# A second phase table in a buffer of its own, made before the back rotations, and a weight ring of three slots

### What does this kernel compute?

```python
for l in range(2):
    proj = rmsnorm(x, g_mix[l]) @ w_in[l] + b_in[l]
    q, k, v, fz, u, cz, gz = split(proj)
    att = fox_attention(q, k, v, log_sigmoid(fz))
    # s5: 16 groups x 64 complex states
    a_bar = exp(lam * dt); b_bar = (a_bar - 1) / lam * b
    xs = scan(a_bar, u @ b_bar)            # x[t] = a_bar * x[t-1] + bu[t]
    ssm = glu(gelu(real(xs @ c) + d * u))
    conv = silu(layernorm(depthwise_conv31(glu(cz))))
    merged = g0 * (att @ w_att) + g1 * (ssm @ w_ssm) + g2 * (conv @ w_conv)
    x = x + merged @ w_o[l]
    x = x + (swiglu(rmsnorm(x)) if l == 0 else moe_top2_of_8(rmsnorm(x)))
return rmsnorm(x, g_final)
```

### What does the change do?

The second half's table gets 2 x 4 x 256 floats per partition, taken from the fourth slot of the ring. GpSimd makes both tables in one loop and turns all four pairs back in a second one; its waits before the second table go away. The ring of mixers and dense layer has three slots; the ring of the experts keeps its seven.

```diff
--- before.py
+++ after.py
@@ -24,7 +24,7 @@
 ROUND_MAGIC = 12582912.0
 
 UNIT = 2048
-TRUNK_RING = 4
+TRUNK_RING = 3
 TRUNK_SPLIT = 3
 UNIT_RING = 7
 SPLIT_RING = 3
@@ -67,7 +67,7 @@
 
 
 
-        WEIGHTS = (TRUNK_RING + TRUNK_SPLIT) * UNIT
+        WEIGHTS = (TRUNK_RING + TRUNK_SPLIT) * UNIT + 2 * HJ * T
         arena = sb("arena", [P, WEIGHTS + KT * T + 48 * T])
         raw = arena[:, 0:TRUNK_RING * UNIT].rearrange("p (r n) -> p r n", n=UNIT)
         raw_hi = over("raw_hi", [P, TRUNK_SPLIT, UNIT], F32R, "arena", 4 * TRUNK_RING * UNIT)
@@ -80,7 +80,8 @@
         MIX_ONLY = at
         gates = arena[:, at:at + 24 * T].rearrange("p (n t) -> p n t", t=T)
         at += 24 * T
-        phase = arena[:, at:at + 2 * HJ * T].rearrange("p (c j t) -> p c j t", c=2, t=T)
+        phases = tuple(arena[:, b:b + 2 * HJ * T].rearrange("p (c j t) -> p c j t", c=2, t=T)
+                       for b in (at, WEIGHTS - 2 * HJ * T))
         at += 2 * HJ * T
         state = arena[:, at:at + 2 * HJ * T].rearrange("p (c j t) -> p c j t", c=2, t=T)
         at += 2 * HJ * T
@@ -472,10 +473,7 @@
 
                     if l and half == 0:
                         pool.wait_ge(S_["dve_bu"], l * PER["dve_bu"])
-                    if half:
-                        pool.wait_ge(S_["dve_bu"], l * PER["dve_bu"] + 2)
-                        pool.wait_ge(S_["pool_back"], l * PER["pool_back"] + 2)
-                    cs, sn = phase[:, 0], phase[:, 1]
+                    cs, sn = phases[half][:, 0], phases[half][:, 1]
                     link(pool.memset(cs[:, :, 0:1], 1.0))
                     link(pool.memset(sn[:, :, 0:1], 0.0))
                     w, n = 1, 0
@@ -500,11 +498,12 @@
                     if half == 0:
                         spread_matrices(1)
 
+                for half in range(2):
                     for q in range(2):
                         pair = 2 * half + q
                         pool.wait_ge(S_["dve_scan"], l * PER["dve_scan"] + pair + 1)
                         y_re, y_im = (state[:, c, 2 * q:2 * q + 2] for c in range(2))
-                        c_, s_ = (phase[:, c, 2 * q:2 * q + 2] for c in range(2))
+                        c_, s_ = (phases[half][:, c, 2 * q:2 * q + 2] for c in range(2))
                         ta, tb = back_tmp[:, 0], back_tmp[:, 1]
                         link(pool.tensor_tensor(ta, y_im, s_, ALU.mult))
                         link(pool.tensor_tensor(tb, y_re, s_, ALU.mult))
```

### Where does the old version spend its time?

How to read it: one execution, slowest core, us unless ns; L and a number is a source line. 1 busy time by engine, 2 the same in 40 slices (tenths; PEclk the granted TensorE clock), 3 DMA queues, 4 the chain that set the end, 5 groups by cost and what they waited for, 6 DMA issues and landing times.

```text
span 1824.8 us, 24043 instructions
## 1 busy us (share of the span) xinstructions
PE 1677.5 (92%) x9072; PEld 1449.9 (79%) x9072; DVE 1374.6 (75%) x1188; ACT 1045.2 (57%) x897; POOL 244.2 (13%) x314
## 2 busy tenths in 40 slices
PE   6978898999899769699999999999999999999996
PEld 6967787999799768578788788788787787787884
DVE  6596865454458696588888789789789788788885
ACT  6442234433454133377677677677677676776774
POOL 2957300000264730000000000000000000000000
PEclk9989899999899889899999999999999999999998
DMA  7432243555353224589989899799799799799892
GB/s 202 139 116 70 83 151 128 187 189 186 130 177 124 70 81 140 200 296 373 332 319 383 291 366 373 273 376 371 276 376 370 281 371 360 272 374 342 318 382 85
DMA packets 236370, 453.25 MB, mean 248 GB/s; under 512 B 12827, under 2 KB 86843, under 8 KB 236299
## 3 DMA queue, kind: packets, MB, share of 16 engines
q1 hardware_dynamic: 235557, 451.51, 69.5%
q0 software_dynamic: 464, 0.69, 0.2%
q10 hardware_dynamic: 277, 0.08, 0.0%
HBM read 451.20 MB, written 1.05 MB: 248 GB/s over the span
## 4 chain that ended last, share of the span: by engine, by line
PE 73%; DVE 11%; POOL 7%; ACT 4%; issue 4%; DMA 1%; SPq 0%; ACTq 0%; DVEq 0%; POOLq 0%
PE bank L1248 22%; PE bank L1250 21%; PE bank L1249 21%; PE bank L1244 6%; PE bank L1568 2%; ACT unit_hi L726 2%; DVE conv_acc L961 1%; DVE arena L916 1%; PE bank L1522 1%; DVE raw_lo L811 1%; DVE unit_lo L1086 1%; POOL arena L489 1%; POOL arena L493 1%; DVE probs L939 1%; POOL arena L491 1%
## 5 line engine op out<-in xcount | busy, mean ns | idle before, releaser
L1086 DVE TENSOR_TENSOR unit_lo<-arena,unit_hi 128x2048 fp32r<-128x2048 f32 x336 | 765.5, 2290 | 143.8 <-ACT unit_hi L726 143.0
L726 ACT ACTIVATE unit_hi<-arena 128x2048 fp32r<-128x2048 f32 x336 | 643.1, 1919 | 217.2 <-PE bank L1250 217.2
L1248 PE MATMUL bank<-unit_hi,picked_hi 128*128 128x512 f32 x896 | 357.3, 399 | 7.5 <-DVE unit_lo L1086 5.2
L1250 PE MATMUL bank<-unit_hi,picked_lo 128*128 128x512 f32 x896 | 349.5, 390 | 0.0
L1249 PE MATMUL bank<-unit_lo,picked_hi 128*128 128x512 f32 x896 | 349.0, 390 | 0.0
L1248 PE MATMUL bank<-hT_hi,raw_hi 128*128 128x256 f32 x960 | 283.9, 296 | 59.2 <-DVE raw_lo L811 36.0
L1249 PE MATMUL bank<-hT_lo,raw_hi 128*128 128x256 f32 x960 | 280.4, 292 | 0.0
L1250 PE MATMUL bank<-hT_hi,raw_lo 128*128 128x256 f32 x960 | 279.9, 292 | 0.0
L811 DVE TENSOR_TENSOR raw_lo<-arena,raw_hi 128x2048 fp32r<-128x2048 f32 x83 | 191.7, 2314 | 102.7 <-ACT raw_hi L557 101.5
L1248 PEld LDWEIGHTS bank<-hT_hi,raw_hi 128*128 128x128 f32 x960 | 193.5, 202 | 63.4 <-issue 38.9
L1248 PEld LDWEIGHTS bank<-unit_hi,picked_hi 128*128 128x128 f32 x896 | 168.3, 188 | 45.4 <-DVE unit_lo L1086 8.1
(11 more groups left out here) (303 smaller groups left out, 1857.3 us busy)
## 6 DMA issues: line engine op xcount, KB each, us to landing
arena<-in_moe_w_gate SPq DMA_DIRECT2D x112, 1024.0 KB, 6.6
arena<-in_moe_w_up SPq DMA_DIRECT2D x112, 1024.0 KB, 6.9
arena<-in_moe_w_down SPq DMA_DIRECT2D x112, 1024.0 KB, 6.3
arena<-in_w_in SPq DMA_DIRECT2D x42, 1024.0 KB, 4.9
arena<-in_ffn_w_gate SPq DMA_DIRECT2D x11, 1024.0 KB, 5.1
arena<-in_ffn_w_up SPq DMA_DIRECT2D x11, 1024.0 KB, 5.1
arena<-in_ffn_w_down SPq DMA_DIRECT2D x11, 1024.0 KB, 4.9
arena<-in_w_o SPq DMA_DIRECT2D x8, 1024.0 KB, 4.9
```

What stands on the lines that cost most here:

```text
L726: act.activation(unit_hi[:, q], unit_raw[:, r], ACT.Copy).then_inc(g["split_hi"], 1)
L1086: dve.tensor_tensor(unit_lo[:, q], unit_raw[:, r], unit_hi[:, q].bitcast(F32), ALU.subtract).then_inc(g["split_lo"], 1)
L1248: pe.matmul(o, lhs_hi, rhs_hi, start=first, stop=False)
L1250: return pe.matmul(o, lhs_lo, rhs_hi, start=False, stop=last)
```

### How long did it take before?

| what | value |
|---|---|
| device time, three runs | 1825.84, 1827.37, 1828.16 us |
| profiled execution: span on its page (its device time is among or near the three, not listed apart) | 1824.8 us |
| TensorE busy | 1677.5 us, 92% |
| VectorE busy | 1374.6 us, 75% |
| GpSimd busy | 244.2 us, 13% |
| chain that ended last, by engine | PE 73%, DVE 11%, POOL 7%, ACT 4%, issue 4%, DMA 1% |
| ScalarE's copy of a unit (L557), mean | 1913 ns |
| TensorE busy from 300 to 480 us (dense layer) | 180.0 of 180 us |
| GpSimd, pair 0 turned back (L509 to L514), first mixer | 96.50 to 107.03 us |
| GpSimd, pair 1 turned back (L509 to L514), first mixer | 121.68 to 130.26 us |
| VectorE's idle time for the second table, layer 0 and layer 1 | 13.35 and 13.35 us |

### What was expected?

The mixers were taken to wait for GpSimd's phase table, the dense layer to be bound by TensorE. A gain of 2 layers x (3 - 1) = 4 us gave 1823.5 us, with 1812 to 1835 as the range.

### What happened to the run time?

The kernel needs nearly the same time, 0.41% more.

The changed kernel takes 1834.99 us (median of 5 runs, 1832.97 to 1835.62) against 1828.14 us before (5 runs): ratio 1.0041, 95% interval 1.0028 to 1.0054. It is slower by 6.9 us.

The account below looks back on a forecast made before the run.

Parts of the forecast that it names:

- What bounds the place: In both mixers, work around the state space branch's second half waits for GpSimd's phase table; VectorE idles 13.35 us.
- What the earlier table gives back: Mixers: table right behind the first; rotation at best 10 us sooner, 2 to 4 after slower conv taps; 3 per layer.
- The 8.7 us per pair: GpSimd in the mixers: each of two back rotations, both falling into the conv taps, was taken as 8.7 us.
- What three slots cost: Weight ring of mixers and dense layer: dense layer should hold; 1 us per layer taken off in the mixers.
- The sum of 9.3 against 11.4: Per weight unit: transfer 5.1, ScalarE's copy 1.9, VectorE's difference 2.3 make 9.3 us against two TensorE units, 11.4.
- The 1 us per layer: Taken off in the mixers, where ScalarE and VectorE have other work beside the three-slot ring.
- The way to the other side: Landings of 7 us instead of 5.1 use up 2.1 us slack; 33 dense units and mixers' projections lose tenths each: 1836 us.

Follow-up runs that it names:

- the three with four slots: Kernel before (1828.14 us); second table in x_sb, made ahead of all back rotations (1827.78 us); its control, second table in x_sb but made at the old place (1828.05 us).

### Why the prediction of 1823.5 us was wrong

The forecast was 4 us of gain: 3 us per layer from the earlier table, less 1 us per layer for the ring. Measured were 6.9 us of loss. Both terms failed: the table's was worth nothing that could be measured, and the ring's cost was 6 to 7 us in all instead of 2. That 1834.99 us lies just under the upper end of the range, 1835, is luck; a slower kernel had been given a chance of 0.22.

**What bounds the place: right.** VectorE waited 13.35 us in each layer for the second phase table. After the change the wait for the table is gone, and what is left of it, 6.12 and 3.57 us, is for TensorE's input matmuls.

**What the earlier table gives back: a term of +3 us per layer that came out at zero; right in mechanism, its cost priced too low.** The prediction said that both turnings-back would fall into the conv taps, slow them by 5.4 us and the table's wide steps by 2 more, and leave 2 to 4 us of 10. Those 7.4 us were 8.6: taps, splits and attention output came out that much later in the first mixer. The 8.7 us per pair were too few as well, as pair 0 had taken 10.5 us before and the two together took 18.7 us beside the taps. The prediction had nothing for what stood behind them: TensorE, idle for 5.1 us, then did the sixteen transposes in 3.67 us instead of 1.97 and the input matmuls in 2.91 instead of 1.99, at a granted clock of 0.50 from 160.3 to 165.5 us, the lower of its two levels, against 1.00 in the same work before. That is 2.6 us more, and 8.6 and 2.6 exceed the 10 us of room between the end of the input matmuls before, 155.6 us, and the start of the rotation. The rotation of pair 2 started 1.3 us later, not 2 to 4 us sooner. In the second mixer the clock stayed at 1.00, and the gain, counted from the rotation of pair 0, was still only 0.6 us, as the taps took the rest. With this part alone and four slots the kernel took 1827.78 us, ratio 1.0004 (0.9995 to 1.0012): zero within the noise, where +3 us per layer were in the sum. With five of six operations of the turning back of pairs 0 and 1 left out as well, it took 1807.86 us (0.9902), and the rotation of pair 2 started 10 us sooner than before the change. Against the kernel with the table ahead, from which it differs in nothing else, that is 20 us less: so much did GpSimd's wide operations beside the taps cost over both layers. How much of the 20 us the earlier table alone would give if the taps weren't slowed is not shown, as a shorter turning back would bring the table forward in its old place too.

**What three slots cost: the step that failed, and the main cause of the loss.** The prediction put a load, a copy and a difference (9.3 us) against two units of TensorE (11.4) and took off 1 us per layer, 2 us in all. Three slots alone, run twice, took 1832.32 and 1833.52 us, ratios 1.0037 (1.0025 to 1.0050) and 1.0039 (1.0027 to 1.0051). **The main cause of the measured loss of 6.9 us (1.0041) is the ring of three slots**; with the table's part at zero within the noise, the ring accounts for all of it, save for the 2 us at most that the interval of that part leaves. The sum of 9.3 against 11.4 was right for TensorE in the dense layer, where the changed kernel took 201.0 us, and the three with four slots 199.8, 200.7 and 200.7. The 1 us per layer, which stood for the other work of ScalarE and VectorE in the mixers, was taken from no row, and there the term failed. ScalarE and VectorE are in fixed order: a transfer that begins when the unit three back is released lands after they have reached its copy, and they stand there with other work behind it. ScalarE's waits for weight transfers rose from 13.8 to 201.9 us. Where work that TensorE needs stands behind such a wait, it is paid: in layer 1 the convolution's gating product came 2.8 us late to TensorE, and the stretch from the residual sum to the first rotation took 75.6 instead of 72.6 us. About 3 us of the ring's cost are located in this way; for the rest no place was found that stands out from the differences between traces. That the blocked order is the cause of those 3 us is read from the traces and not shown by a run. The run that put one split behind the gating product took TensorE's wait away, but VectorE took it over ahead of the rotation: the stretch still took 75.5 us, and the time of 1832.57 us, ratio 1.0031 (1.0020 to 1.0041), can't be told from the ring alone.

**The way to the other side: near the measured time by luck.** A loss, to 1836 us, was to come from landings of 7 us in place of 5.1. Landings stayed at 4.8 to 5.1 us in the dense layer. The transfers took no longer from issue to landing; with one slot fewer each could be issued only one unit later, and two engines waited for them in order.

### What carries over to other kernels?

Before taking a slot from a weight ring, count not the bound engine's slack but, for each load, the moment at which the in-order engines reach the work on that slot, and what stands behind it. When work of GpSimd is moved, look at what VectorE does at the new time: here a short operation of VectorE with two SBUF operands beside a chain of wide GpSimd operations took as long as one of those, 1.40 us instead of 0.51. A gap in TensorE ahead of short work on the critical path can cost twice: behind 5.1 us of idle time the transposes ran at a granted clock of 0.50 and took 3.67 us, behind 0.4 to 1.7 us of it they ran at 1.00 and took 1.97.

### What did the runs show of the hardware?

A chain of wide operations on GpSimd and one of short operations on VectorE run one for one. A tap (both tensors in SBUF, 256 elements) takes 3.60 / 7 = 0.51 us alone; six took 8.38 us, 1.40 each, beside GpSimd's 1.32 us operations on 512 elements, which are spaced 1.40 us apart. A weight split between the taps, 2048 elements, took 3.23 us instead of 2.29. The scans slow down too, when the table's last steps and the first of the turning back run beside them in layer 1 of the changed kernel:

```profile
591.05 6.18 DVE L915 TENSOR_TENSOR_SCAN arena<-sm,arena 128x256 f32<-128x256 f32 x4
597.27 1.20 DVE L954 TENSOR_SCALAR conv_acc<-conv_in,cols 128x256 f32<-128x256 f32 x1
```

Four scans take 2.87 us alone and took 6.18 here, and the first tap 1.20 instead of 0.41. The rotation's products, one operand in PSUM, kept their 0.69 us beside the table's steps of 512 elements (585.30 to 586.71 us in the changed kernel). Of the two sums there, both operands in SBUF, the second took 1.08; the first kept its 0.69, and GpSimd's step beside it took 1.58 instead of 1.04. The Trainium skill's page "SBUF — State Buffer", section "Who interferes with whom", says that an instruction of VectorE with two SBUF inputs contends with a GpSimd instruction that reads SBUF, that the port pair which the two engines share is an exclusive lock, and that VectorE with at most one SBUF input outside the two-port modes does not contend. The taps at 1.40 us and the products at 0.69 us agree with it. The first tap has one SBUF tensor as input and slowed down all the same; whether it ran in a two-port mode, no row here shows.
